# Moving the tail queries' attention into the first segment's steps, shifting VectorE's pair blocks by one step, and removing the pauses after small chunks

## The diff under test

- The tails' attention is cut into 8 units (a pair of heads, 30 key blocks), whose scores, sums, exponentials and values are put between the first segment's steps (H_SCORES, H_SUM, H_EXP, H_VALUES). Scores go to banks 6 and 7; values to columns 260 to 325 of the steps' own value banks 4 and 5, with weights of 128 columns (16 queries, the rest is not used) instead of 16; VectorE copies them off (HACC) at each pair's end. K and V of a unit have four buffers, and the later units are loaded at steps 5, 9, 13 and 17.
- The steps' own buffers lie where the front does not use the memory, so that the first K, V and Q loads are issued ahead of the front's end. The loads of the first linear work go at steps 20 to 28, and WD's in 11 pieces from step 42.
- In the last pass of the front, UH moves ahead, TOT before the Q chunks, and CUM and REF after QH; TensorE no longer waits there for all engines.
- REST, the pause that the plan counts after a small chunk of transposes or of AT, goes from 1.5 to 0.
- VectorE's block of a pair comes 3 steps after the plan's end instead of 2, and the first tap of the gate tile (tap2) is done with the gate chunk, a chunk ahead of the rest.

```diff
@@ -46,7 +46,14 @@
 OT_AFTER = (NCH - 2, NCH - 1)
 DN_AFTER = {3: (1, 0), 5: (1, 1), 8: (2, 0), 11: (2, 1), 14: (3, 0), 17: (3, 1)}
 DN_MIX = {0: (1, 0), 3: (1, 1), 6: (2, 0), 9: (2, 1), 12: (3, 0), 15: (3, 1)}
-REST = 1.5
+REST = 0.0
+H_SCORES = {-2: (0,), 0: (1,), 4: (2,), 8: (3,), 12: (4,), 16: (5,), 20: (6,), 24: (7,)}
+H_VALUES = {2: 0, 6: 1, 10: 2, 14: 3, 18: 4, 22: 5, 26: 6, 30: 7}
+H_SUM = {-1: 0, 1: 1, 5: 2, 9: 3, 13: 4, 17: 5, 21: 6, 25: 7}
+H_EXP = {2: 0, 6: 1, 10: 2, 14: 3, 18: 4, 22: 5, 26: 6, 30: 7}
+H_LOAD = {5: 4, 9: 5, 13: 6, 17: 7}
+H_FIRST = (20, 22, 24, 26, 28)
+WD_AT = tuple(range(42, 86, 4))
 OUT_AT = {9: 0, 10: 1, 19: 2, 20: 3}
 X_AT = {12: 0, 21: 1}
 SQ_AFTER = {2: 0, 7: 1, 13: 2, 19: 3}
@@ -60,13 +67,16 @@
     out = []
     if own:
         out += [("VA", t) for t in range(4)] + [("U", t) for t in range(4)]
+    if last:
+        out += [("UH", 0)]
     if own:
         out += [("V", t) for t in range(4)] + [("F", 0)]
         for t in range(4):
             out += [("K", t)] if last else [("K", t), ("T", t)]
         out += [("Q", t) for t in range(4)]
         if last:
-            out += [("UH", 0), ("QH", 0)]
+            out[-2:-2] = [("TOT", 0)]
+            out += [("QH", 0), ("CUM", 0), ("REF", 0)]
         out += [("M", t) for t in range(4)]
     else:
         out += [("K", t) for t in range(4)]
@@ -77,8 +87,7 @@
         else:
             out += [("F", 0), ("VT", 0)]
     if last:
-        out += [("MH", 0), ("TOT", 0)] + [("A", t) for t in range(4)]
-        out += [("CUM", 0), ("AH", 0), ("REF", 0)]
+        out += [("MH", 0)] + [("A", t) for t in range(4)] + [("AH", 0)]
     return out
 
 
...
@@ -204,7 +213,8 @@
     plan = Plan(st, st.last[3] + 5, ("OT", NS - 1, 0, 0))
     NST = st.n
     NPT, NKR, NVR, NPR, NQR = 6, 4, 4, 3, 3
-    NBH = 60
+    NBH, NHU, NKU = 60, 8, 4
+    HB2 = NBH // 2
     PV_LAG = 1
     V_AHEAD, WGE_AHEAD, WGD_AHEAD = 7, 10, 13
 
...
+        PT = [T("PT%d" % i, [128, 2, SEG], BF16) for i in range(NPT)]
+        VP2 = [T("VP%d" % i, [128, 2, 4 * VW], BF16) for i in range(NPR)]
+        WG = [T("WG%d" % i, [128, 2, NB, 2], F32) for i in range(2)]
+        KR = [T("KR%d" % i, [128, 512], BF16) for i in range(NKR)]
+        VR = [T("VR%d" % i, [128, 4 * VW], BF16) for i in range(NVR)]
+        QR = [T("QR%d" % i, [128, SEG], BF16) for i in range(NQR)]
+        OB = [T("OB%d" % i, [128, 4, 512], BF16) for i in range(2)]
+
         with contextlib.ExitStack() as eh:
-            KH2 = T("KH2", [128, SEQ], BF16, eh)
-            VH2 = T("VH2", [128, NB * VW], BF16, eh)
-            PH = [T("PH%d" % i, [128, NB * NT], BF16, eh) for i in range(2)]
-            T("PADH", [128, 8 * 2568 - SEQ - NB * VW - 2 * NB * NT], BF16, eh)
-            KVH = [T("KVH%d" % i, [128, SEQ + NB * VW], BF16, eh) for i in range(2)]
-            KH = [KVH[0][:, 0:SEQ], KVH[1][:, 0:SEQ], KH2]
-            VH = [KVH[0][:, SEQ:], KVH[1][:, SEQ:], VH2]
-            SH = [T("SH%d" % i, [128, NB * NT], F32, eh) for i in range(2)]
-            BH = [T("BH%d" % i, [128, NB, 8], F32, eh) for i in range(2)]
+            T("PADH", [128, 464], BF16, eh)
+            KVU = [T("KVU%d" % i, [128, HB2 * (128 + VW)], BF16, eh) for i in range(NKU)]
+            KU = [KVU[i][:, 0:HB2 * 128] for i in range(NKU)]
+            VU = [KVU[i][:, HB2 * 128:] for i in range(NKU)]
+            SH = [T("SH%d" % i, [128, 2, HB2 * NT], F32, eh) for i in range(2)]
+            BH = [T("BH%d" % i, [128, 2, HB2, 8], F32, eh) for i in range(2)]
+            PH = [T("PH%d" % i, [128, 2, HB2 * NT + 112], BF16, eh) for i in range(2)]
             OBH = T("OBH", [128, 512], BF16, eh)
+            HACC = T("HACC", [128, 4, 2, 65], F32, eh)
+            HDEN = T("HDEN", [128, 8], F32, eh)
...
-            def load_h(hp):
-                b = hp % 3
-                sp.dma_start(out=KH[b][:, 0:NBH * 128], in_=ksc[hp][:, 0:NBH * 128]).then_inc(s_kh[b], 16)
-                sp.dma_start(out=VH[b][:, 0:NBH * VW], in_=vsc[hp][:, 0:NBH * VW]).then_inc(s_vh[b], 16)
+            def load_u(u):
+                b, hp, k0 = u % NKU, u // 2, u % 2 * HB2
+                if u >= NKU:
+                    sp.wait_ge(s_hpv, u - NKU + 1)
+                sp.dma_start(out=KU[b], in_=ksc[hp][:, k0 * 128:(k0 + HB2) * 128]).then_inc(s_kh[b], 16)
+                sp.dma_start(out=VU[b], in_=vsc[hp][:, k0 * VW:(k0 + HB2) * VW]).then_inc(s_vh[b], 16)
...
+            sp.wait_ge(s_full, fr.ring[(15, "QH", 0)] + 1)
+            for n in range(NKR):
+                load_k(n)
+            load_q(0)
+            for n in range(NVR):
+                load_v(n)
+            for m in range(1, NQR):
+                load_q(m)
             sp.wait_ge(s_trev, fr.tr[(15, "A", 3)] + 1)
             sp.dma_start(out=oasc[:, :, 7 * SEG:8 * SEG].rearrange("h p t -> p h t"), in_=ASTG[:]).then_inc(s_ast, 16)
             sp.wait_ge(s_kst, 16 * 16)
             sp.wait_ge(s_vst, 16 * 16)
             sp.wait_ge(s_qst, 16 * 8)
             sp.wait_ge(s_ast, 16 * 8)
-            sp.wait_ge(s_full, fr.ring[(15, "QH", 0)] + 1)
-            load_h(2)
             sp.wait_ge(s_adone, 4)
...
-            for n in range(NKR):
-                load_k(n)
-            for n in range(NVR):
-                load_v(n)
-            for m in range(NQR):
-                load_q(m)
-            sp.wait_ge(s_hpv, 1)
-            load_h(3)
-            load_w(0)
-            load_oa(0)
-            load_x(0, 0)
-            load_x(0, 1)
-            for i in range(8):
-                sp.dma_start(out=X[1][2 * i:2 * i + 2, 3, :], in_=x_d[2 * i * SEG + 510:2 * i * SEG + 512, :]).then_inc(s_xh, 16)
-            sp.wait_ge(s_hpv, 4)
-            sp.dma_start(out=WD[:].rearrange("p c n -> p (c n)"), in_=wdsc).then_inc(s_wd, 16)
+            def load_first(z):
+                if z == 0:
+                    load_w(0)
+                elif z == 1:
+                    load_oa(0)
+                elif z < 4:
+                    load_x(0, z - 2)
+                for i in range(8 if z == 4 else 0):
+                    sp.dma_start(out=X[1][2 * i:2 * i + 2, 3, :], in_=x_d[2 * i * SEG + 510:2 * i * SEG + 512, :]).then_inc(s_xh, 16)
 
             def store_out(i, t):
                 sp.wait_ge(s_out, 4 * i + t + 1)
@@ -636,6 +649,15 @@
 
             lin = 0
             for s in range(NST + 1):
+                if s in H_LOAD:
+                    load_u(H_LOAD[s])
+                if s in H_FIRST:
+                    load_first(H_FIRST.index(s))
+                if s == WD_AT[0]:
+                    sp.wait_ge(s_outth, 1)
+                if s in WD_AT:
+                    k = 2 * WD_AT.index(s)
+                    sp.dma_start(out=WD[:, k:k + 2, :].rearrange("p c n -> p (c n)"), in_=wdsc[:, k * 1024:(k + 2) * 1024]).then_inc(s_wd, 16)
...
+                            if p == 15 and t == 0:
+                                weights(0)
+                                weights(1)
...
+                        if p == 15 and t == 3:
+                            softplus()
...
-            a.wait_ge(s_adone, 4)
-            for hp in range(4):
-                for e in range(2):
-                    n = 2 * hp + e
-                    a.wait_ge(s_sh, n + 1)
-                    if hp:
-                        a.wait_ge(s_hpv, hp)
-                    a.activation(out=PH[e][:, :], in_=SH[e][:, :], func=AF.Exp).then_inc(s_ph, 1)
-            a.wait_ge(s_oht, 1)
-            a.copy(out=OUTTH[:, 4:8, :], in_=bank16(6)[:, 0:4 * NT].rearrange("p (k t) -> p k t", k=4)).then_inc(s_outth, 1)
...
+            def h_exp(u):
+                a.wait_ge(s_sh, u + 1)
+                if u >= 2:
+                    a.wait_ge(s_hpv, u - 1)
+                a.activation(out=PH[u % 2][:, :, 0:HB2 * NT], in_=SH[u % 2][:, :, :], func=AF.Exp).then_inc(s_ph, 1)
+
+            def h_out():
+                a.wait_ge(s_oht, 1)
+                a.copy(out=OUTTH[:, 4:8, :], in_=bank16(6)[:, 0:4 * NT].rearrange("p (k t) -> p k t", k=4)).then_inc(s_outth, 1)
...
+                if s in H_EXP:
+                    h_exp(H_EXP[s])
+                if s == st.last[3] + 5:
+                    h_out()
+                if s + WGE_AHEAD in st.first[2:]:
                     weights(st.first.index(s + WGE_AHEAD))
...
+                        v.tensor_copy(out=REF[:].rearrange("p r h -> p (r h)"), in_=bank(b)[:, 0:192]).then_inc(e, 1)
+                        v.wait_ge(e, n // N_ABANK + 1)
+                        v.sem_inc(s_c, 1)
+                        weights(0)
+                        weights(1)
             v.sem_inc(s_adone, 1)
-            v.wait_ge(s_adone, 4)
-
-
-            for hp in range(4):
+
+
+            for u in range(2):
+                v.memset(PH[u][:, :, HB2 * NT:], 0.0)
+
+            def h_sum(u):
+                hp, k0 = u // 2, u % 2 * HB2
+                if u >= 2:
+                    v.wait_ge(s_sh, u - 1)
+                v.tensor_tensor(out=BH[u % 2][:, :, :, :],
```

(192 more changed lines are left out.)

20 lines of the change are left out of this document (removed).

## The computation

```python
h = rms_norm(x, norm_mix_g[l]); z = h @ w_in[l]          # u_a, v_a, q_b, k_b, v_b, f_logit
out_a = spatial_gating(u_a, v_a, sg_ln_g[l], sg_w[l], sg_b[l])
out_b = forgetting_attention(q_b, k_b, v_b, f_logit)     # 8 heads of 64, decay c[t]-c[s]
x = x + jnp.concatenate([out_a, out_b], axis=-1) @ w_out[l]
x = x + conv_ffn(rms_norm(x, norm_ffn_g[l]), w_up[l], w_conv[l], b_conv[l], w_down[l])
return rms_norm(x, norm_final_g)

# forgetting_attention
s = einsum('bhtd,bshd->bhts', qi, k) * scale + ci[..., :, None] - c[:, :, None, :]
s = where(kpos <= qpos, s, -inf); p = softmax(s)
out = einsum('bhts,bshd->bthd', p, v)

# conv_ffn
a = h @ w_up; a = causal_depthwise_conv(a, w_conv, width=3) + b_conv
g, val = split(a, 2); return (silu(g) * val) @ w_down
```

## Baseline

| what | value |
|---|---|
| median of 3 runs | 2542.52 us (2540.99 to 2545.18) |
| profiled execution | 2541.64 us; span of the slowest core 2540.1 us (cores 2525.4 to 2540.1) |
| PE busy | 2310.8 us (91%), 21518 matmuls |
| DVE busy | 1881.4 us (74%) |
| ACT busy | 1806.2 us (71%) |
| POOL busy | 300.5 us (12%) |
| chain that ended last | PE 60%, DVE 17%, issue 13%, ACT 5%, DMA 2% |
| DMA | 383.84 MB, mean 151 GB/s |

### One profiled run, no edit

How to read it: one execution, slowest core, us unless ns; L and a number is a source line. 1 busy time by engine, 2 the same in 40 slices (tenths; PEclk the granted TensorE clock), 3 DMA queues, 4 the chain that set the end, 5 groups by cost and what they waited for, 6 DMA issues and landing times.

```text
span 2540.1 us, 65774 instructions; the slowest of 8 cores (2525.4 to 2540.1 us)
## 1 busy us (share of the span) xinstructions
PE 2310.8 (91%) x21518; PEld 1126.1 (44%) x21518; DVE 1881.4 (74%) x3468; ACT 1806.2 (71%) x2417; POOL 300.5 (12%) x386
## 2 busy tenths in 40 slices
PE   5899999986789999999999999899989999998997
PEld 2444444445445444444444444344444444444443
DVE  5777777763579958786787588768777886788696
ACT  4576666623778877788787788678888887876462
POOL 1000000000001001110120022012201220221241
PEclk9999999977989999999999999999999999999998
DMA  9889998667335323343344244333443333333231
GB/s 276 241 226 273 281 276 262 217 230 253 95 101 160 126 91 120 121 146 107 116 133 144 85 130 129 134 95 118 133 132 116 130 120 122 114 126 118 84 100 67
DMA packets 233960, 383.84 MB, mean 151 GB/s; under 512 B 18832, under 2 KB 181136, under 8 KB 230432
## 3 DMA queue, kind: packets, MB, share of 16 engines
q1 hardware_dynamic: 233344, 379.04, 48.1%
q10 hardware_dynamic: 288, 0.59, 0.1%
HBM read 318.09 MB, written 61.47 MB: 149 GB/s over the span
## 4 chain that ended last, share of the span: by engine, by line
PE 60%; DVE 17%; issue 13%; ACT 5%; DMA 2%; SPq 1%; DVEq 1%; ACTq 0%; POOL 0%; POOLq 0%; PEldq 0%
PE PS L1727 18%; PE PS L1640 10%; PE PS L1737 10%; PE PS L1618 9%; PE PS L1684 4%; PE PS L1460 3%; ACT PT L926 3%; PE PS L1465 1%; DVE VP L1185 1%; DVE Y L1247 1%; DVE ACTT L1256 1%; DVE LNS L1020 1%; DVE LNS L1018 1%; DVE SQ L1019 1%; PE PS L1590 1%
## 5 line engine op out<-in xcount | busy, mean ns | idle before, releaser
L926 ACT ACTIVATE PT<-PS 128x1024 bf16<-128x1024 f32 (+3 forms) x1152 | 1077.2, 988 | 259.7 <-PE PS L1618 230.8
L1727 PE MATMUL PS<-HT,WR 128*128 128x512 bf16 x2816 | 736.0, 386 | 23.4 <-ACT AG L899 9.9
L1640 PEld LDWEIGHTS PS<-VP,PT 128*128 128x128 bf16 x8832 | 383.6, 99 | 350.3 <-issue 224.4
L1411 POOL COPY AG<-AHALO 128x2 f32<-128x2 f32 x352 | 250.7, 725 | 2077.9 <-PE PS L1727 1148.2
L1640 PE MATMUL PS<-VP,PT 128*128 128x65 bf16 x8832 | 470.9, 196 | 19.8 <-DVE OB L1204 19.4
L1185 DVE TENSOR_TENSOR VP<-VR,WG 128x1040 bf16<-128x1040 bf16 x288 | 355.4, 1237 | 126.6 <-PE PS L1640 119.2
L1618 PE MATMUL PS<-QR,KR 64*128 64x512 bf16 (+2 forms) x2304 | 365.7, 381 | 58.6 <-ACT PT L926 55.1
L1727 PEld LDWEIGHTS PS<-HT,WR 128*128 128x128 bf16 x2816 | 235.7, 99 | 218.6 <-issue 46.5
L1737 PE MATMUL PS<-WD,ACTT 128*128 128x512 bf16 x1232 | 320.8, 384 | 0.0
L1460 PE MATMUL PS<-WIN,HTA 128*128 128x512 bf16 (+1 forms) x1600 | 268.5, 320 | 5.6 <-DVE SQ L1098 5.2
L1283 DVE SCALAR_TENSOR_TENSOR Y<-AG,WC,Y 128x512 f32<-128x512 f32 x332 | 257.0, 779 | 0.0
(11 more groups left out here) (199 smaller groups left out, 1980.9 us busy)
## 6 DMA issues: line engine op xcount, KB each, us to landing
WR<-wusc SPq DMA_DIRECT2D x176, 512.0 KB, 3.8
VR<-vsc SPq DMA_DIRECT2D x288, 130.0 KB, 3.3
KR<-ksc SPq DMA_DIRECT2D x288, 128.0 KB, 3.2
XA<-x SPq DMA_DIRECT2D x15, 2048.0 KB, 15.2
WST<-w_up SPq DMA_DIRECT2D x44, 512.0 KB, 9.1
WR<-wosc SPq DMA_DIRECT2D x16, 1024.0 KB, 5.9
X<-x SPq DMA_DIRECT2D x16, 1024.0 KB, 7.1
out<-X SPq DMA_DIRECT2D x32, 512.0 KB, 3.0
```

The source lines that it names most:

```text
L926: a.activation(out=PT[s % NPT][:, :, d * 128:512], in_=sc[:, :, d * 128:512], func=AF.Exp).then_inc(s_exp, 1)
L1411: p.tensor_copy(out=AG[u % 4][:, 0:2], in_=AHALO[:, x, y, 2 * i:2 * i + 2]).then_inc(s_hal, 1)
L1640: r = pe.matmul(PSUM[:, o:o + 65], lhsT=PT[s % NPT][:, e, q * 128:(q + 1) * 128], rhs=VP2[n % NPR][:, q // 2, (kb % 4) * VW + 65 * e:(kb % ...
L1727: r = pe.matmul(b, lhsT=WR[:, q % 4, k * 256 + y * 128:k * 256 + (y + 1) * 128], rhs=HT[:, k, :], start=(k == 0), stop=(k == 7))
```

## On the chip

Faster: a run takes 1.8% less time than it did.

The changed kernel takes 2498.0 us in the median (2495.07 to 2498.38) against 2542.44 us (2540.99 to 2545.18): the ratio is 0.9821, with a 95% interval of 0.9801 to 0.9840, or about 44 us less.

A forecast was written before the change was run, and what follows sets the result against it. The prediction saw no engine as the bound where the change acts, and TensorE as the bound later. It summed 2542.5 - 33 (merged stretch) - 3 (main loop) to about 2506 us, range 2486 to 2526 us.

The forecast's parts named there:

- two terms: Whole kernel: 33 us less from the merged stretch before linear work and 3 us net from the main loop.
- The merge: Before linear work: tails' stage of 55 us removed, its matmuls added to the first segment's 32 steps; 33 us less.
- the reading of the stretch before: Tails and first steps before the change: from 554.6 us to linear work near 655 us.
- the end of the front: End of the front: eleven matmuls (LT, C, REF; 6.2 us) partly go among earlier work; 4 us off.
- the length of the merged stretch: First segment's steps with tails: 31 + 36 + 5 us for waits = 72 us, from 550 to 622 us.
- The loads of K and V whose waits were to go: Tails and first steps: waits of 9.6 us for the KVH load and 13.0 us for the VR load are removed.
- The loop: Main loop: later blocks make some AG waits useful time, TensorE meets evictions of its transposes sooner; 3 us gained net.
- The mechanism named: Main loop: blocks one step later turn some of VectorE's 111 us of head-of-queue waits for AG evictions into useful time.
- The pauses: Main loop: without pauses TensorE meets evictions of its transposes sooner; no size of its own, inside the 3 us net.
- The way to the other side: Main loop: late AG release costs TensorE 0.2 us at 176 pairs, 35 us; about 2545 us; slower by over 0.2%: 0.04.

## Review

### Why the total was right and its two halves were wrong

The prediction was 2506 us (2486 to 2526), 36.5 us less than before; the measured time is 2498.0 us, 44 us less. Direction and range held. The sum had two terms, and each was mis-sized, in opposite directions; that the total came so near is luck.

**The main cause.** The gain has two halves of nearly the same size. With the merge of the tails' attention alone (and the new order of the front and of the loads that goes with it), the loop left as before, the kernel took 2519.5 us, 21 us less than the kernel before beside it (2540.7), nearly all of it ahead of linear work. The other 22 us or so come from the two small edits, above all from VectorE's pair blocks one step later: put on top of the merge alone, that step took the kernel to 2501.2 us.

**The merge: predicted 33 us, measured 20.6 us to the first linear work.** The reasoning, that the serial stage of the tails goes and its matmuls fill time in the first segment's steps, was right. Of the 12 us that are missing, 5 lie in the reading of the stretch before, 2 in the end of the front and 6 in the length of the merged stretch.

- The stretch before was read on one core, the slowest of the profile, from 554.6 to 655 us; in the median of the cores it ran from 552.4 to 650.1 us, 97.7 us instead of 100.
- The front was to end 4 us earlier, as TOT, CUM and REF moved ahead. It ended 0.8 us earlier (552.4 to 551.6 us in the median of the cores). C was ready 8 us sooner, but VectorE's chain of gating sums and products, about 9 us of work in alternation with TensorE's transposes, now ran behind it and not ahead of it. Swapping two serial pieces saves neither.
- The merged stretch was to take 72 us, 31 us of the steps' own TensorE work, 36 us of the tails' and 5 us of waits; it took 77.9 us in the median. On the slowest core TensorE was busy for 59 of 77 us, 8 less than the 67 of the sum, and idle for 18 instead of 5, of which some 12 us were stops of 1.3 to 3.1 us with no wait behind them, beside 16 KB packets of the instruction queue, with the data queue 94% busy around the longest, from K and V for the tails. Without the loads of the second half of the tails (7.9 MB, four units of 960 and 975 KB), and with the same instructions, linear work began 10.6 us earlier, and the stretch lost 5.3 us of idle time and 5.1 us of what the clock took away. So the waits were the term that was sized too low: the matmuls were priced by TensorE's busy time, and what their loads cost was in no term. Such stops stood in the tails' stage before as well, 2.56 and 4.17 us long on core 2, outside the 36.3 us of busy time that the sum started from.
- The loads of K and V whose waits were to go, 9.6 and 13.0 us, are stretches of the chain in which a transfer ran; TensorE itself stood still for 2.5 us behind the first (582.2 to 584.7 us on core 2). They were no terms of the sum.

**The loop: predicted 3 us, measured 24 us from step 40 to step 1151.** The mechanism named, a block moved later lets VectorE do something useful instead of waiting at the head of its queue, was right, and its size was eight times too small. The sum looked at VectorE's own waits for AG (111 us), which fell by 13 us, and not at who stood behind the block. With the pause as before, the changed block order lowered the wait of ScalarE for the decay weights from 10.2 to 6.8 us (longest 5.2 to 2.4), TensorE's wait for OB (the attention's output, normalised by VectorE) from 20.6 to 12.1 us, and its wait for AG copies (ScalarE's, which empty the banks of the up-projection) from 9.6 to 6.7 us (longest 5.1 to 2.1; numbers of core 3); in the median of the cores TensorE's idle time fell from 111.9 to 99.1 us. At one place the whole chain can be read: VectorE's weights behind a pair block, ScalarE's exponential of them for 5.24 us, the AG copy behind that, and TensorE idle for 5.11 us; the other waits were not followed so far. The block one step later, alone, left 0.79 us of that; the early first tap alone left 5.04 us.

**The clock gave back the rest.** In the loop TensorE's idle time fell by 14.5 us, and what a granted clock below full took away by another 9.4 us, from 42.7 to 33.3 us. In the loop the granted clock stands at 1.0 or 0.5 of full speed, its levels of 2.4 and 1.2 GHz: on core 3 of the kernel before, TensorE had stood idle for 1.3 us or more in sum just ahead of each of the 19 stretches at the lower level. In the median of the cores the number of such stretches fell from 19 to 13. The prediction had no term for this. The Trainium skill ("TensorE: Matmul & The Clock Gate", part 1) describes the same two levels, with the clock set by how busy the array has lately been; this agrees. Between the experiments the clock's part varied: with the later block alone 40.1 us were lost to it and the loop took 1656.0 us, with the early tap beside it 32.4 and 1652.3 us, so a difference of some 4 us between two kernels can't be put down to one edit.

**The pauses.** Taking them out was predicted to cost a little. With the blocks as before it gained 11 us of loop (the kernel went from 2519.5 to 2507.3 us), with the later blocks 1.8 us (2498.2 to 2498.0 us), inside the uncertainty. With the blocks as before, the loop without pauses is 9 us behind the one with them at step 400 and 12 us ahead at step 840, so the cause stays open; a plan whose linear work falls on other steps is the candidate, which was not tried. Why next to nothing is left of it beside the later blocks, no run shows.

**The way to the other side.** It held that later blocks release AG so late that TensorE waits 0.2 us more for each pair. TensorE's wait for AG copies ahead of the up-projection did not grow: from 700 to 2360 us it was 9.9 us in total before and 8.4 us after (slowest cores).

### What to carry to other kernels

When a block of work is moved within an engine's queue, price what stands behind it and not only its own wait: list the small instructions that another engine's head of queue is waiting for, and follow one long wait of the bounding engine back through every queue. When two stages are merged, add their DMA demand as well as their engine time, and count stops called issue, and the clock behind them, as a cost of dense short matmuls beside large loads. Read a stretch's ends as a median of the cores, and before crediting a reordering of serial work, ask which piece is now last.

### What the runs showed of the hardware

TensorE stopped for up to 4.5 us (core 5 of the changed kernel, at 592.5 us) with no wait behind it in the profile, beside a 16 KB packet of the instruction queue, while large loads kept the data queue over 90% busy (93.9% from 592 to 597 us there); with the loads gone, the same instructions ran without those stops, until a stop of 4.7 us came behind the next large load. The packets' own time was 0.9 to 1.2 us each on core 4 of the changed kernel, so most of the longest stops was not the transfer itself. In a loop of 1,674 us, 14.5 us less idle time went with 9.4 us less lost to the granted clock.
